# Projecting a second pair of tiles while the weights arrive, and splitting the last two tiles' final norm

## What was changed

The sample's transposed input gets a place of its own, hTS, in the two t1 buffers, which are not written before the first mixes; the mask that lay there moves to Spb. With the hT wait gone, xT(2), xT(3) and the F, Q, V and I projections of round 1 stand within the part in which weights arrive; xl(1), xl(2), xl(3) and xl(4) are issued earlier among the weights. prepare (the spatial bias) stands later, in projection banks. For the last two tiles the sum of squares, the scaling and the store go by halves, the second half's scaling on VectorE (yh), and the last v output's gain and bias move from VectorE to GpSimd. The order within the repeated rounds is changed too.

```diff
-        t1 = sbn(2, "t1_", [128, 512], BF16)
+        t1all = sb("t1all", [128, 1024], BF16)
+        t1 = [t1all[:, 512 * k:512 * k + 512] for k in range(2)]
+        hTS = t1all[:].rearrange("p (c t) -> p c t", c=8)
...
             def xT(i):                       # VectorE
                 w.wait_ge(t_xT, xo(i) + 1)
-                if i in (2, 3):
-                    for full in (t_FS, t_QS, t_ZAS, t_ZBS, t_US):
-                        w.wait_ge(full, 1)
-                    w.wait_ge(t_V, xo(SI) + 1)
-                    w.wait_ge(t_I, xo(SI) + 1)
-                elif i in (4, 5):
+                if i in (4, 5):
...
-                o = hT[1][:, :, 0:128] if i == SI else hT[i // 2 % 2][...]
+                o = hTS if i == SI else hT[i // 2 % 2][...]
...
# TensorE's order, head
-            xT(0), xT(1), F(0, 0), xT(SI), F(0, 1), FS(), QS(), Q(0, 0), Q(0, 1), ZA(0, 0), ZA(0, 1), ZAS(), ZBS(), ZB(0, 0), US(), ZB(0, 1)
-            U(0, 0), scores_sample(), U(0, 1), V(0), V(1), V(SI), I(0), scores(0), xT(2), I(1), I(SI), xT(3), F(1, 0), F(1, 1), prepare(), o_u(0)
-            scores(1), state(1, 0), ZA(1, 0), Q(1, 0), onT(0), state(1, 1), mix(0), Q(1, 1), o_u(1), ZA(1, 1), mix(1), out(0, 0), ZB(1, 0), ZB(1, 1)
-            out(0, 1), state(1, 2), xT(4), onT(1), U(1, 0), U(1, 1), state(1, 3), V(2), out(1, 0), V(3), out(1, 1), xT(5), I(2), I(3)
+            xT(0), xT(1), F(0, 0), F(0, 1), xT(SI), FS(), Q(0, 0), QS(), Q(0, 1), xT(2), xT(3), F(1, 0), ZA(0, 0), F(1, 1), Q(1, 0), ZA(0, 1), ZAS()
+            ZB(0, 0), Q(1, 1), ZB(0, 1), ZBS(), U(0, 0), U(0, 1), V(0), scores_sample(), US(), V(1), scores(0), V(SI), I(0), I(1), V(2), I(SI)
+            o_u(0), I(2), scores(1), V(3), I(3), prepare(), state(1, 0), o_u(1), mix(0), ZA(1, 0), onT(0), state(1, 1), ZB(1, 0), mix(1), ZB(1, 1)
+            ZA(1, 1), out(0, 0), out(0, 1), xT(4), state(1, 2), U(1, 0), onT(1), U(1, 1), state(1, 3), out(1, 0), out(1, 1), xT(5)
...
# TensorE's order, rounds 2 to 6
-                o_turn(r), mix(s), F(r, 0), scores(a), F(r, 1), scores(b), o_u(a), onT(s), state(r, 0), ZA(r, 0), Q(r, 0), out(s, 0), mix(a)
-                out(s, 1), Q(r, 1), onT(a), state(r, 1), o_u(b), ZA(r, 1), ZB(r, 0), mix(b), out(a, 0), out(a, 1), ZB(r, 1), state(r, 2), onT(b)
-                U(r, 0), U(r, 1), xT(n0), V(c), state(r, 3), out(b, 0), V(d), I(c), out(b, 1), xT(n1), I(d)
+                mix(s), o_turn(r), scores(a), F(r, 0), F(r, 1), scores(b), o_u(a), state(r, 0), ZA(r, 0), onT(s), Q(r, 0), out(s, 0), out(s, 1)
+                mix(a), Q(r, 1), onT(a), state(r, 1), o_u(b), ZB(r, 0), ZA(r, 1), mix(b), out(a, 0), out(a, 1), ZB(r, 1), state(r, 2), onT(b)
+                U(r, 0), U(r, 1), xT(n0), V(c), state(r, 3), V(d), I(c), out(b, 0), out(b, 1), xT(n1), I(d)
...
+            def fsh(i):                      # ScalarE, first half; fsq takes the second
+                e.activation(on[y % 2][:], xres[y % 3][:, 0:512], AF.Square, accum_out=ssh[y % 2][:]).then_inc(a_fsh, 1)
...
+            def yh(i):                       # VectorE, second half; fsc and yg take the first
+                w.wait_ge(g_rsf, y + 1)
+                o = xres[y % 3][:, 512:1024]
+                e.scalar_tensor_tensor(o, o, rsf[y % 2][:], gf_bc[:, 512:1024], ALU.mult, ALU.mult).then_inc(v_yh, 1)
...
# transfers' order
-            xl(0), par_in(), weights(0), xl(1), xl(SI), weights(1), weights(2), weights(3), xl(2), weights(4), weights(5), xl(3), mask_in()
-            weights(6), prep_in(), const_in(), weights(7), weights(8), xl(4), s0l(0), s0l(1), s0l(2), xl(5), xr(0), vst(SI), s0x(1, 0), xr(1)
+            xl(0), par_in(), xl(1), weights(0), xl(SI), weights(1), xl(2), weights(2), xl(3), weights(3), prep_in(), weights(4), weights(5)
+            mask_in(), xl(4), weights(6), weights(7), weights(8), const_in(), xr(0), xl(5), s0l(0), vst(SI), s0l(1), s0l(2), s0x(1, 0), xr(1)
```

More of the change, by code:

```diff
@@ L28 @@
 SQ = 5
+LAST = (NTILE_P - 2, NTILE_P - 1)
 TILES = [[2 * r, 2 * r + 1] for r in range(NR)]
@@ L161, in build_nc @@
         ssf = sbn(2, "ssf", [128, 1])
+        ssh = sbn(2, "ssh", [128, 1])
         rsf = sbn(2, "rsf", [128, 1])
@@ L199, in build_nc @@
         WbdT32 = xres[2][:, 512:1024]
-        smask = t1[0][:].bitcast(F32)
+        smask = Spb[0][:].bitcast(F32)
         def f32view(t, pat):
@@ L251, in build_nc @@
         a_osq, v_rso, g_rso, v_on, t_m, v_t1, g_P, g_mixB = (sem(n) for n in ("a_osq", "v_rso", "g_rso", "v_on", "t_m", "v_t1", "g_P", "g_mixB"))
-        t_onT, v_mixA, t_out, v_res, a_fsq, v_rsf, g_rsf, a_fsc, g_y = (sem(n) for n in (
-            "t_onT", "v_mixA", "t_out", "v_res", "a_fsq", "v_rsf", "g_rsf", "a_fsc", "g_y"))
+        t_onT, v_mixA, t_out, v_res, a_fsq, v_rsf, g_rsf, a_fsc, g_y, a_fsh, v_yh, g_vout = (sem(n) for n in (
+            "t_onT", "v_mixA", "t_out", "v_res", "a_fsq", "v_rsf", "g_rsf", "a_fsc", "g_y", "a_fsh", "v_yh", "g_vout"))
         t_scS, v_sTmS, t_kTS, v_KhTS, a_s0b, v_KhTm, t_q, a_oq, t_uq, v_snew, t_oT = (sem(n) for n in (
@@ L289, in prepare @@
                 w.wait_ge(v_wc, 4)
-                for bk, W32, row, done in ((SC, WcT32, bsrow, t_cP), (OB, WbdT32, bsrowS, t_cS)):
-                    take(bk)
+                for key, W32, row, done, read in ((("C", 0), WcT32, bsrow, t_cP, a_cP), (("C", 1), WbdT32, bsrowS, t_cS, a_cS)):
+                    bk = proj_bank(key)
+                    freed[bk] = (read, 1)
                     e.matmul(banks[bk][:], ones1[:], row, start=True, stop=False)
@@ L295, in prepare @@
                     mm.then_inc(done, 1)
-                freed[SC], freed[OB] = (a_cP, 1), (a_cS, 1)
             def xT(i):
@@ L332, in feat_sample @@
                     for c in range(8):
-                        mm = e.matmul(banks[bk][:, hs(b)], w_in_sb[:, c, col:col + 128], hT[1][:, c, 0:128], start=(c == 0), stop=(c == 7))
+                        mm = e.matmul(banks[bk][:, hs(b)], w_in_sb[:, c, col:col + 128], hTS[:, c, :], start=(c == 0), stop=(c == 7))
                 mm.then_inc(full, 1)
@@ L340, in rows @@
                 weights_in(g)
-                src = hT[1][:, :, 0:128] if i == SI else hT[i // 2 % 2][:, :, 128 * (i % 2):128 * (i % 2) + 128]
+                src = hTS if i == SI else hT[i // 2 % 2][:, :, 128 * (i % 2):128 * (i % 2) + 128]
                 for c in range(8):
@@ L515, in tensor @@
-                out(s, 1), Q(r, 1), onT(a), state(r, 1), o_u(b), ZA(r, 1), ZB(r, 0), mix(b), out(a, 0), out(a, 1), ZB(r, 1), state(r, 2), onT(b)
-                U(r, 0), U(r, 1), xT(n0), V(c), state(r, 3), out(b, 0), V(d), I(c), out(b, 1), xT(n1), I(d)
-            F(7, 0), scores(12), F(7, 1), o_u(12), Q(7, 0), scores(13), Q(7, 1), mix(12), I(14), onT(12), V(14), o_u(13), mix(13), I(15), out(12, 0)
-            out(12, 1), onT(13), V(15), out(13, 0), out(13, 1), U(7, 0), scores(14), ZB(7, 0), U(7, 1), o_u(14), scores(15), ZA(7, 0), mix(14)
@@ L519, in tensor @@
-            ZB(7, 1), o_u(15), ZA(7, 1), onT(14), mix(15), out(14, 0), onT(15), out(14, 1), out(15, 0), out(15, 1)
+                mix(s), o_turn(r), scores(a), F(r, 0), F(r, 1), scores(b), o_u(a), state(r, 0), ZA(r, 0), onT(s), Q(r, 0), out(s, 0), out(s, 1)
+                mix(a), Q(r, 1), onT(a), state(r, 1), o_u(b), ZB(r, 0), ZA(r, 1), mix(b), out(a, 0), out(a, 1), ZB(r, 1), state(r, 2), onT(b)
+                U(r, 0), U(r, 1), xT(n0), V(c), state(r, 3), V(d), I(c), out(b, 0), out(b, 1), xT(n1), I(d)
@@ L521, in scalar @@
+            scores(12), F(7, 0), scores(13), o_u(12), F(7, 1), mix(12), Q(7, 0), Q(7, 1), I(14), onT(12), o_u(13), mix(13), out(12, 0), V(14)
+            out(12, 1), V(15), U(7, 0), onT(13), I(15), out(13, 0), out(13, 1), scores(14), U(7, 1), o_u(14), scores(15), ZB(7, 0), ZA(7, 0)
+            ZB(7, 1), onT(14), mix(14), o_u(15), ZA(7, 1), mix(15), out(14, 0), onT(15), out(14, 1), out(15, 0), out(15, 1)
         def scalar(e):
@@ L700, in fsq @@
                     w.wait_ge(v_rsf, y - 1)
-                e.activation(mixT[y % 2][:].rearrange("p c t -> p (c t)"), xres[y % 3][:], AF.Square, accum_out=ssf[y % 2][:]).then_inc(a_fsq, 1)
+                scratch = mixT[y % 2][:].rearrange("p c t -> p (c t)")
+                if i in LAST:
+                    e.activation(scratch[:, 512:1024], xres[y % 3][:, 512:1024], AF.Square, accum_out=ssf[y % 2][:]).then_inc(a_fsq, 1)
+                else:
+                    e.activation(scratch, xres[y % 3][:], AF.Square, accum_out=ssf[y % 2][:]).then_inc(a_fsq, 1)
+            def fsh(i):
+                y = yo(i)
+                w.wait_ge(v_res, 2 * y + 1)
+                w.wait_ge(t_out, 2 * y + 1)
+                e.activation(on[y % 2][:], xres[y % 3][:, 0:512], AF.Square, accum_out=ssh[y % 2][:]).then_inc(a_fsh, 1)
             def fsc(i):
@@ L707, in fsc @@
                 w.wait_ge(g_rsf, y + 1)
-                e.activation(xres[y % 3][:], xres[y % 3][:], AF.Copy, scale=rsf[y % 2][:]).then_inc(a_fsc, 1)
```

(112 more changed lines are left out.)

## The program it belongs to

```python
def _mixer_layer(x, s0, lb, norm_g, w_in, hgrn_norm_g, sgu_ln_g, sgu_ln_b, w_s, b_s, w_out):
    h = _rms_norm(x, norm_g)                       # D = 1024
    proj = jnp.einsum('bld,de->ble', h, w_in)      # 1024 x 3584
    q, f, i, z_a, u, v, z_b = jnp.split(proj, splits, axis=-1)   # 512 columns each
    forget = lbr + (1.0 - lbr) * jax.nn.sigmoid(f)
    o_a, s_new = _hgrn2_chunked(silu(q), log(forget), 1.0 - forget, i, s0)
    o_a = _rms_norm(o_a, hgrn_norm_g) * silu(z_a)
    v_n = _layer_norm(gelu(v), sgu_ln_g, sgu_ln_b)
    o_b = gelu(u) * _chunk_spatial_mix(v_n, w_s, b_s) * silu(z_b)
    out = x + jnp.concatenate([o_a, o_b], axis=-1) @ w_out       # 1024 x 1024
    return out, s_new, v_open
# one layer; prompt 8 x 2048 rows from a zero state, sample 128 x 8 rows from state_hgrn;
# then y = _rms_norm(out, final_norm_g) of both, and the states and last chunk's v_n are outputs
```

## The kernel as it stood

| | before |
|---|---|
| time, median of 3 (lowest to highest) | 396.66 us (396.25 to 398.61) |
| profiled execution, its time | 397.3 us |
| its span (slowest core; all cores 390.2 to 395.6) | 395.6 us |
| TensorE busy | 329.8 us (83%) |
| TensorE busy from 120 to 345 us | 215.4 of 225.0 us |
| ScalarE busy | 261.6 us (66%) |
| VectorE busy | 261.1 us (66%) |
| GpSimd busy | 209.3 us (53%) |
| bytes moved | 57.31 MB |

### Its profile

One profiled execution on the slowest core, in us unless ns is written; L12 is line 12 of the kernel. 1 busy time (PEld: TensorE's weight loads), 2 busy tenths in 40 slices (PEclk: granted clock), 3 DMA queues, 4 the chain that ended last, 5 costly groups with the idle time before them and its releaser, 6 DMA issues.

```text
span 395.6 us, 8933 instructions; the slowest of 8 cores (390.2 to 395.6 us)
## 1 busy us (share of the span) xinstructions
PE 329.8 (83%) x2784; PEld 235.2 (59%) x2808; DVE 261.1 (66%) x589; ACT 261.6 (66%) x515; POOL 209.3 (53%) x186
## 2 busy tenths in 40 slices
PE   0187759667999999998999899999899999979870
PEld 0066646334776577667766776677648766636630
DVE  1256597663877588588868886867368738897750
ACT  2439858335786498839873987475957983775822
POOL 5210093510177526762776277626992687368365
PEclk9999969868799999999999999999999999999997
DMA  7989999974342421644175315700550043400214
GB/s 194 330 279 226 326 327 247 253 255 130 111 133 81 135 62 53 211 140 146 51 210 178 106 45 191 244 2 2 163 210 5 0 161 109 159 1 2 108 53 159
DMA packets 36624, 57.31 MB, mean 145 GB/s; under 512 B 2786, under 2 KB 20066, under 8 KB 36580
## 3 DMA queue, kind: packets, MB, share of 16 engines
q1 hardware_dynamic: 36580, 56.76, 45.5%
HBM read 42.85 MB, written 13.89 MB: 143 GB/s over the span
## 4 chain that ended last, share of the span: by engine, by line
PE 49%; ACT 12%; issue 11%; DVE 11%; DMA 10%; POOL 4%; SPq 1%; POOLq 1%; DVEq 1%; ACTq 0%
PE bank L321 21%; PE bank L468 12%; PE bank L343 9%; DMA gu<-w_in 4%; DMA xin<-xp 2%; ACT Tt L565 2%; ACT L565 2%; PE bank L306 2%; ACT mixT L701 2%; DMA Kh<-w_in 2%; DVE w_in_sb L765 2%; SPq L1157 1%; DMA s0buf<-s 1%; DVE bb L806 1%; DVE stat L837 1%
## 5 line engine op out<-in xcount | busy, mean ns | idle before, releaser
L321 PE MATMUL bank<-hT,w_in_sb 128*128 128x256 bf16 x1280 | 154.9, 279 | 5.3 <-ACT s0b L583 2.9
L321 PEld LDWEIGHTS bank<-hT,w_in_sb 128*128 128x128 bf16 x1280 | 125.9, 100 | 25.7 <-issue 6.3
L468 PE MATMUL bank<-w_out_sb,mixT 128*128 128x512 bf16 x263 | 61.2, 379 | 3.3 <-ACT gu L635 1.3
L343 PE MATMUL bank<-w_in_sb,hT 128*128 128x512 bf16 x257 | 61.6, 387 | 1.6 <-ACT gu L635 0.5
L1107 POOL TENSOR_TENSOR rso<-rso,mhalf 128x4 f32<-128x4 f32 x17 | 17.4, 1022 | 52.5 <-DVE rso L934 52.5
L468 PEld LDWEIGHTS bank<-w_out_sb,mixT 128*128 128x128 bf16 x272 | 25.8, 98 | 32.5 <-issue 4.8
L343 PEld LDWEIGHTS bank<-w_in_sb,hT 128*128 128x128 bf16 x272 | 26.2, 99 | 29.9 <-issue 3.0
L1122 POOL TENSOR_TENSOR xres<-xres,gf_bc 128x1024 f32<-128x1024 f32 x17 | 40.0, 2353 | 6.9 <-ACT xres L708 6.9
L656 ACT ACTIVATE vhat<-gv,vrs 128x512 bf16<-128x512 f32 x16 | 13.0, 811 | 37.6 <-DVE vrs L850 37.6
L1141 POOL TENSOR_TENSOR mixT<-t,gu 128x512 bf16<-128x512 bf16 x16 | 19.5, 1221 | 32.5 <-DVE t L954 32.2
L978 DVE TENSOR_TENSOR xres<-bank,xres 128x512 f32<-128x512 f32 x34 | 23.4, 689 | 12.0 <-PE bank L468 11.7
(11 more groups left out here) (171 smaller groups left out, 663.8 us busy)
## 6 DMA issues: line engine op xcount, KB each, us to landing
xin<-xp SPq DMA_DIRECT2D x16, 512.0 KB, 5.3
xres<-xp SPq DMA_DIRECT2D x16, 512.0 KB, 4.2
yp<-xres SPq DMA_DIRECT2D x16, 512.0 KB, 3.0
xres<-w_in SPq DMA_DIRECT2D x20, 256.0 KB, 7.3
s0buf<-s SPq DMA_DIRECT2D x16, 256.0 KB, 3.1
ss_o<-s0buf SPq DMA_DIRECT2D x16, 256.0 KB, 3.3
mixT<-w_in SPq DMA_DIRECT2D x8, 256.0 KB, 8.5
s0buf<-w_in SPq DMA_DIRECT2D x5, 256.0 KB, 6.6
```

The lines of the kernel that those rows point to most:

```text
L321: mm = e.matmul(banks[bk][:, bl * 256:(bl + 1) * 256], w_in_sb[:, c, col:col + 128], hT[r % 2][:, c, :], start=(c == 0), stop=(c == 7))
L343: mm = e.matmul(banks[bk][:], src[:, c, :], w_in_sb[:, c, 512 * g:512 * g + 512], start=(c == 0), stop=(c == 7))
L468: mm = e.matmul(banks[bk][:], mixT[yo(i) % 2][:, c, :], w_out_sb[:, c, 512 * hf:512 * hf + 512], start=(c == 0), stop=(c == 7))
```

## On the chip

The edit saved 1.4% of the run time.

The changed kernel takes 391.09 us (median; 389.46 to 391.97), against 396.66 us before. The ratio is 0.9859, 95% interval 0.9817 to 0.9902: 5.6 us less (4 to 7 us). The prediction was 386.2 us with a range of 380 to 394 us: the time lies in the range and on the faster side, but the gain is little over half of the 10.5 us forecast. Ratios are taken over undisturbed executions alone, of which the kernel with Q, V and I taken back has two.

The account below looks back on a forecast made before the run. The prediction took TensorE as the bound, busy 215.4 of the 225.0 us from 120 to 345, except at the kernel's two ends. Its sum was 396.7 - 7 - 1.5 - 2 = 386.2 us, range 380 to 394.

Parts of the forecast that it names:

- Where the gain comes from: Head, 30 to 95 us: Q, V and I of round 1 fill about 17 us of idle TensorE; 7 us gained.
- a shorter chain and a higher clock: Head: F-to-scores chain of round 1 starts earlier, waits and lowered clock after 80 us shrink; 1.5 us more.
- not all can be free: Head, while weights arrive: up to 9 us of matmuls per weight group, held-back casts delay weights; 7 of 10.5 us gained.
- The head's size: Part before round 2: 7 us from the moved projections and 1.5 us from chain, waits and clock.
- The tail: Last tile: scaling and multiplying by halves in parallel saves about 0.6 + 1.1 us, half the squares 0.5; 2 us.
- the orders of rounds 2 to 6; I count nothing: Repeated rounds 2 to 6: under 10 us of idle to win from, so no gain was counted.
- strongest way to the other side: Interleaved ScalarE and VectorE orders delay casts: weights end 10 us later, repeated rounds lose 2 us, about 400 us.

## Looking back

### Why the direction was right and the size wrong

**Where the gain comes from: right.** The forecast was that Q, V and I of round 1, 10.5 us of matmuls, leave the part in which TensorE is the limit for a part in which it waits for weights, with 7 us of them gained and 1.5 us for a shorter chain and a higher clock. (The 1.8 us per group of matmuls stands in the rows as 1.91 and 1.89 us; two groups back to back took 3.65 us, so 1.8 is right for work in a row.) Measured on TensorE's timeline, the head is 7.4 us shorter (round 2 begins at 124.9 us and not 132.3, mean of the cores). This is the main cause of the outcome: with the three projections alone taken back behind the weights, and all else of the change in, the kernel took 1.0051 times the time before (1.0014 to 1.0089), about 398.7 us against 391.1 us, and round 2 began at 131.8 us. Without them no net gain is left: the tail's 1.7 us and 0.5 us of the head go into rounds 2 to 6, which take 199.1 us in that kernel. The forecast that not all can be free held too: 6.9 of the 10.5 us come out, and the last piece of w_out was cast at 91.8 us with them and at 88.8 us without (90.0 us before the change).

**The head's size.** 8.5 us were forecast for the head, 7.4 came. That difference is inside the variation between profiles: the four kernels with the new head reach round 2 at 122.8 to 124.9 us, 7.4 to 9.5 us ahead of the kernel before. A wait that the prediction didn't name is new there: TensorE stands 7.7 us for the normalised tile 3 (36.7 to 44.4 us). It replaces waits for weights, as TensorE's busy time from 30 to 60 us is 20.6 us, against 20.2 before. The win is after 60 us, most of it from 80 to 95 us: 14.5 of 15 us busy in place of 11.5, and twice the columns. The higher clock came only in part: 1.00 in place of 0.91 from 60 to 80 us and 0.89 in place of 0.77 from 80 to 95 us, but 0.83 in place of 0.89 from 30 to 60 us.

**The tail: right.** 2 us were forecast, and the time from the last matmul to the end fell from 10.9 to 9.2 us, 1.7 us. Scaling and gain of the last tile take 2.1 us by halves on two engines, against 3.6 us.

**The step that failed: "the orders of rounds 2 to 6; I count nothing".** They lose. Rounds 2 to 6 take 200.1 us, before 196.6. The new orders alone, put into the kernel before, cost 2.6 us (ratio 1.0065, 1.0029 to 1.0101; rounds 2 to 6: 199.4 us). With the old orders put back into the changed kernel, rounds 2 to 6 take 197.4 us and the ratio is 0.9827 (0.9792 to 0.9862), 1.3 us better, and 2.7 us better by those rounds. The prediction took the 215.4 of 225.0 busy us of TensorE (under 10 us of idle) as a bound on what could be won, and its sum had no term for a loss; only its strongest way to the other side named 2 us lost in the repeated rounds, beside weights 10 us late.

**Why the orders lose: known in part.** One part is VectorE held up by GpSimd. Over rounds 2 to 6 VectorE is busy 142.2 us before and 151.5 us changed, with 337 and 336 instructions. About half of that rise is E, the result of a subtraction on VectorE (12.6 us in the five rounds against 7.6): in rounds 2, 3 and 4 it took 3.37 us, where GpSimd's multiplication by the final gain had started 0.1 us before it, and 1.73 us in the kernel before, where a shorter GpSimd instruction ran. With that multiplication moved behind one small instruction (a power, 1.0 us), E was never over 1.23 us, VectorE was busy 144.4 us, and rounds 2 to 6 took 1.4 us less; the whole took 0.9781 (0.9731 to 0.9830), of which about 2 us are a head of the same code that came out quicker. The three rounds with the slow E gave 1.6 us of it. A second part is GpSimd's own queue, which the same move changed: in rounds 5 and 6 the multiplication (2.4 us) stood ahead of the power that VectorE's `on` needs, and TensorE waited 1.44 and 0.59 us for `on`; these waits went, but one of 1.99 us for the next normalised tile came. So 1.4 of the 3.5 us are shown to hang on that one place in GpSimd's order, the two effects were not tried apart, and the other 2.1 us stay open. TensorE's order by itself is not the cause: with it alone put back the time rose to 1.0004 of before (0.9977 to 1.0032).

The Trainium skill, in "SBUF — State Buffer", section "Who interferes with whom", has this as a rule: a VectorE instruction with two inputs in SBUF contends with a GpSimd instruction that reads SBUF, and the second to start waits for the first's end. The trace agrees for E: it ended 1.1 us after the multiplication did, near the 1.2 us that it takes alone. Applied to the diff, the rule would have had one ask which pairs of the two engines the new orders bring side by side.

**The sum.** Forecast 7 + 1.5 + 2 = 10.5 us. By the timelines 7.4 + 1.7 - 3.5 (rounds 2 to 6) - 0.4 (round 7) = 5.2 us, and 5.6 us (4 to 7) in the timed runs. With the loss of the orders put in its place, the forecast would have been about 7.

**What stays open.** Most of what is left lies in round 2. It takes 40.8 us in the changed kernel, 39.1 with either the old head or the old orders, and 38.4 with both. TensorE waits 0.64 us for sTm and 0.27 us for hT of VectorE and 0.94 us for a cast of the sample's state on ScalarE there; before, the first two waits were not there and the third was 0.27 us. A product on VectorE that makes Spb takes 2.85 us, beside GpSimd's last multiplication of the head, and 0.68 us in the kernel before; this fits the same cause, but was not tried apart. With the multiplication of rounds 2 to 6 moved, the one of the head stays where it is, Spb still takes 2.85 us, and round 2 takes 40.4 us.
